# A decoder block with gathered experts: the first gate exponent and two value steps between the last key scores, one V row summed by VectorE

**Trace summary.** The page is one execution under the profiler, slowest core; times in us unless marked ns, Lnnn a source line. Parts: engine busy times, 40 slices in busy tenths (PEclk is TensorE's granted clock), DMA queues, the critical chain, the costliest instruction groups (busy, mean ns, idle before and its releaser), DMA issues.

```text
span 954.8 us, 9746 instructions
## 1 busy us (share of the span) xinstructions
PE 797.7 (84%) x2912; PEld 440.5 (46%) x2912; DVE 651.7 (68%) x1691; ACT 412.5 (43%) x1159; POOL 279.5 (29%) x262
## 2 busy tenths in 40 slices
PE   3999999999887988878787789788687777777785
PEld 2444678889853544445454356333232222222222
DVE  5532459966478979796757786876967667586755
ACT  3211313241256886642334544556534344443433
POOL 0000000000133534554333434534363342534330
PEclk9899899979999999999999999998899999999999
DMA  9975226772199999999999999999999999999993
GB/s 368 420 318 229 89 86 244 293 309 127 44 363 419 409 421 420 377 422 418 419 419 419 420 417 421 421 421 422 421 423 419 422 422 421 421 422 421 421 421 151
DMA packets 47619, 342.31 MB, mean 359 GB/s; under 512 B 5392, under 2 KB 6608, under 8 KB 11088
## 3 DMA queue, kind: packets, MB, share of 16 engines
q0 software_dynamic: 37152, 268.45, 68.0%
q1 hardware_dynamic: 9968, 72.79, 19.1%
q10 hardware_dynamic: 448, 0.46, 0.2%
HBM read 340.64 MB, written 1.05 MB: 358 GB/s over the span
## 4 chain that ended last, share of the span: by engine, by line
DMA 44%; PE 34%; DVE 10%; ACT 6%; issue 4%; POOL 2%; SPq 1%; DVEq 0%
DMA extra<-in_uv,arena 21%; DMA arena<-in_uv,arena 19%; PE banks L764 10%; PE banks L532 5%; PE banks L498 4%; DMA extra<-in_w_ada 3%; PE banks L734 2%; PE banks L704 2%; DVE extra L1648 2%; PE banks L715 2%; DVE arena L1648 2%; POOL extra L877 2%; PE banks L484 1%; PE banks L589 1%; ACT extra L1127 1%
## 5 line engine op out<-in xcount | busy, mean ns | idle before, releaser
L877 POOL DMA_INDIRECT extra<-in_uv,arena x138 | 147.6, 1070 | 474.8 <-DVE arena L1696 258.6
L764 PE MATMUL banks<-extra 128*128 128x512 f32 x500 | 242.6, 617 | 50.7 <-ACT extra L1127 50.6
L764 PE MATMUL banks<-arena,extra 128*128 128x512 f32 x304 | 157.4, 648 | 50.4 <-ACT extra L1127 50.4
L1117 ACT ACTIVATE arena<-arena 128x1 f32<-128x1 f32 x256 | 51.6, 201 | 308.2 <-DVE arena L1648 307.6
L764 PEld LDWEIGHTS banks<-extra 128*128 128x128 f32 x500 | 88.2, 191 | 184.4 <-ACT extra L1127 105.7
L1648 DVE CUSTOM_DVE_ANT_0 extra<-extra 128x1024 f32<-128x1024 f32 x80 | 97.5, 1225 | 35.6 <-DMA extra<-in_uv,arena 34.5
L764 PEld LDWEIGHTS banks<-arena,extra 128*128 128x128 f32 x304 | 55.4, 199 | 139.5 <-ACT extra L1127 92.8
L877 POOL DMA_INDIRECT arena<-in_uv,arena x78 | 86.0, 1102 | 115.4 <-PE banks L764 64.2
L1648 DVE CUSTOM_DVE_ANT_0 extra<-extra,arena 128x1024 f32<-128x1024 f32 x60 | 73.4, 1225 | 44.9 <-DMA extra<-in_uv,arena 44.2
L1127 ACT ACTIVATE extra<-tab,arena 128x128 f32<-128x128 f32 x235 | 94.3, 401 | 7.7
L764 PE MATMUL banks<-ring,extra 128*128 128x512 f32 x136 | 66.6, 614 | 19.9 <-ACT extra L1127 19.9
(11 more groups left out here) (276 smaller groups left out, 1080.1 us busy)
## 6 DMA issues: line engine op xcount, KB each, us to landing
arena<-in_w_late SPq DMA_DIRECT2D x24, 512.0 KB, 8.3
arena<-in_w_ada SPq DMA_DIRECT2D x5, 2048.0 KB, 8.6
arena<-in_w_in SPq DMA_DIRECT2D x4, 2048.0 KB, 21.4
extra<-in_w_gate SPq DMA_DIRECT2D x3, 2048.0 KB, 9.0
extra<-in_w_ada SPq DMA_DIRECT2D x3, 2048.0 KB, 9.0
arena<-in_w_ada SPq DMA_DIRECT2D x4, 1024.0 KB, 11.6
extra<-in_w_ada SPq DMA_DIRECT2D x4, 1024.0 KB, 27.6
extra<-in_w_br SPq DMA_DIRECT2D x2, 2048.0 KB, 14.9
```

The source lines that it names most:

```text
L764: last = nc.tensor.matmul(acc[tt][:, half * 512:(half + 1) * 512], diag[i % DIAGS], uv_slot[SLOT[v]][:, D + half * 512:D + (half + 1) * 51 ...
L877: nc.gpsimd.indirect_dma_start(uv_slot[SLOT[g]], None, A["uv"], bass.IndirectOffsetOnAxis(ap=expert[:, g:g + 1], axis=0)).then_inc(uv_in[S ...
L1117: link(nc.scalar.activation(gel[:, v:v + 1], dots[:, v:v + 1], ACT.Gelu))
```

**Timings so far.**

| | before |
|---|---|
| median of 3 runs (lowest to highest) | 958.55 us (956.85 to 958.88) |
| the profiled execution's own time | 956.58 us |
| its span in the profile | 954.8 us |
| mean granted TensorE clock | 0.959 |
| busy: TensorE / VectorE / ScalarE / GpSimd | 84% / 68% / 43% / 29% |
| DMA: moved, mean rate | 342.31 MB, 359 GB/s |
| DMA shares of the chain of work that ended last | 44% (TensorE 34%, VectorE 10%) |

**Reference program.**

```python
def peer_ffn(h, wq, subkeys, u, v):
    q = (xf @ wq).reshape(T, PEER_HEADS, 2, PEER_HALF)
    s_sub = jnp.einsum("thcd,hcnd->thcn", q, subkeys)
    s_half, i_half = lax.top_k(s_sub, PEER_TOPK)
    ...
    top_s, top_p = lax.top_k(cand, PEER_TOPK)
    eidx = jnp.take_along_axis(cidx, top_p, axis=-1)
    gate = jax.nn.softmax(top_s, axis=-1)
    def one_chunk(args):
        ue = u[ec]
        ve = v[ec]
        act = jax.nn.gelu(jnp.einsum("cd,chkd->chk", xc, ue), approximate=False)
        return jnp.einsum("chk,chkd->cd", gc * act, ve)
# then x = x + g2 * peer_ffn(h), and a final RMSNorm
```

**Modification.** It has two parts. At the front, ScalarE raises the first gates' exponent after m = 4 rather than m = 6 (its table is brought in earlier by a small Exp after the first score copy), and the first two diagonals and value steps are put among the queries and scores of the last heads; for that the score banks and the bank of the h2 rows are swapped so that `acc[0]` is free. At the end, step 254 (the last but one) no longer goes through a diagonal and TensorE: VectorE multiplies its V row by its amount and by `g2row` and adds it to `x1row[1]`.

```diff
-ON_PE = [v for v in range(STEPS) if v not in ON_DVE]
+ON_PE = [v for v in range(STEPS) if v not in ON_DVE and v != STEPS - 2]
...
+EARLY_STEPS = 2
...
-        score_bank = [[BB[2], BB[3]], [BB[1], BB[2]]]
+        score_bank = [[BB[1], BB[2]], [BB[1], BB[2]]]
...  TensorE, in the loop over m
                 if m >= 2:
                     head_scores(0, m - 1)
+                if m > KT - EARLY_STEPS:
+                    value_step(m - 1 - KT + EARLY_STEPS)
                 if m == 3:
-                    rows(BB[1], h2, 0).then_inc(h2row_done, 1)
+                    rows(BB[3], h2, 0).then_inc(h2row_done, 1)
...  TensorE, in the loop over steps
-                if g - 1 in PE_NO:
+                if g - 1 in PE_NO and g - 1 >= EARLY_STEPS:
                     value_step(g - 1)
...  ScalarE
-                nc.scalar.activation(h2row[tt], BB[1 - tt][:, :], ACT.Copy).then_inc(h2row_out, 1)
+                nc.scalar.activation(h2row[tt], (BB[3], BB[0])[tt][:, :], ACT.Copy).then_inc(h2row_out, 1)
...  ScalarE, diagonal(v)
+                if v == LAST[0]:
+                    nc.scalar.activation(amount[:, v:v + 1], gel[:, v:v + 1], ACT.Copy, scale=weight[:, v:v + 1]).then_inc(last_amount, 1)
+                    return
...  ScalarE, in the loop over m
             query_copy(0, 0)
             head_copy(0, 0)
+            nc.scalar.activation(small[:, 9:10], eps[:, 0:1], ACT.Exp)
             for m in range(1, KT + 1):
...
-                if m == 6:
+                if m == 4:
                     gate_exponent(0)
                     nc.scalar.activation(small[:, 9:10], eps[:, 0:1], ACT.Gelu)
+                if m >= KT - EARLY_STEPS:
+                    if m < KT:
+                        diagonal(m - KT + EARLY_STEPS)
...  ScalarE, in the loop over steps
-                diagonal(g)
+                if g >= EARLY_STEPS:
+                    diagonal(g)
...  VectorE, after the loop over steps
+            v = LAST[0]
+            row = uv_slot[SLOT[v]][:, D:2 * D]
+            dve.wait_ge(last_amount, 1)
+            dve.wait_ge(uv_in[SLOT[v]], 16 * (USE[v] + 1))
+            dve.wait_ge(g2row_out, 1)
+            dve.wait_ge(x1row_out, TT)
+            link(V.scalar_tensor_tensor(row, row, amount[:, v:v + 1], g2row, ALU.mult, ALU.mult))
+            link(V.tensor_tensor(x1row[1], x1row[1], row, ALU.add))
```

More of the change, by code:

```diff
@@ L381, in build @@
         g2_ready = sem("g2_ready")
-        first_half_done, last_ready = sem("first_half_done"), sem("last_ready")
+        first_half_done, last_ready, last_amount = sem("first_half_done"), sem("last_ready"), sem("last_amount")
         last_u = [sem(f"last_u{i}") for i in range(len(LAST))]
@@ L1101, in _ @@
                 shift2(0, k)
[L1102 to L1110, removed]
-                if m == 6:
-                    gate_exponent(0)
-                    nc.scalar.activation(small[:, 9:10], eps[:, 0:1], ACT.Gelu)
             def diagonal(v):
@@ L1131, in out_square @@
                 nc.scalar.activation(square[:, lo:hi], x2[tt][:, lo:hi], ACT.Square, accum_out=ssum[:, n:n + 1]).then_inc(sq3_ready, 1)
+            query_copy(0, 0)
+            head_copy(0, 0)
+            nc.scalar.activation(small[:, 9:10], eps[:, 0:1], ACT.Exp)
+            for m in range(1, KT + 1):
+                if m < KT:
+                    query_copy(0, m)
+                if m >= 2:
+                    head_copy(0, m - 1)
+                if m == 3:
+                    h2row_copy(0)
+                if m == 4:
+                    gate_exponent(0)
+                    nc.scalar.activation(small[:, 9:10], eps[:, 0:1], ACT.Gelu)
+                if m >= KT - EARLY_STEPS:
+                    if m < KT:
+                        diagonal(m - KT + EARLY_STEPS)
             for g in range(STEPS):
                 b, i = divmod(g, BLOCK)
-                diagonal(g)
+                if g >= EARLY_STEPS:
+                    diagonal(g)
                 if g - BEHIND in UNIT_AT:
```

**Effect.** Run time stayed within half a per cent, down by 0.47%.

With the change the kernel takes 950.71 us (median of 14 runs, 947.66 to 955.72) against 956.11 us for the kernel before in 14 runs on the same chip (952.12 to 958.88). The ratio is 0.9953, with a 95% interval of 0.9933 to 0.9973: about 4.5 us less, between 2.6 and 6.4. It is not the quotient of the medians, which lie 5.4 us apart; the means of the 14 runs (951.60 and 956.12 us) are 4.5 us apart.

What follows compares the result with a forecast made beforehand. From the first gathers on the DMA engines were taken to bound the kernel, so only their holes and the tail count: 2.2 us (hole) + 0.6 us (tail) = 2.8 us, giving 955.8 us, range 954.2 to 958.0.

Steps and rivals of the forecast that it cites:

- the tail: After the last dot product: one step less on TensorE, VectorE's new passes set the close at 946.0 instead of 946.61, 0.6 us won.
- the rest of the stream: Gathers outside the gap at 278 to 282 us: DMA engines full, so no more than 2.2 us can be gained.
- the hole: Gap in the gather stream at 278 to 282 us, DMA shares 0.43 and 0.46; closing it gives 2.2 us.
- the dot products stood behind the exponent: Front: VectorE idled 4.99 us for the gate exponent, begun with a table load at 270.00; two rounds earlier removes the idling.
- the eighth gather would come about 5 us earlier: Front: gather needing step 0's slot, issued at 279.09 before; step 0's matmuls can end near 274, before the stream runs dry.
- two passes of VectorE: End: passes over 1,024 columns, estimated at 1.23 us each, behind the dot ending at 943.47, setting the new start at 946.0.
- The way to slower that was named: First two diagonals hold ScalarE and TensorE behind late rows, last but one V row late: about 960.6 us; slower, chance 0.06.

**Why the prediction was right or wrong.**

**The cause of the outcome.** The kernel became 0.47% faster (0.9953, interval 0.9933 to 0.9973) because the first gates' exponent was moved up, which keeps the stream of expert gathers from running dry. With the exponent moved up alone, without early value steps and with the old tail, it took 952.08 us against 955.14 us (0.9949, 0.9929 to 0.9969), a gain of the size of the whole change's. With the whole change, but the eighth gather held back until the third value step, 0.9988 (0.9964 to 1.0012) was left, which cannot be told from no gain.

**What bounds the kernel.** The forecast said that only holes in the DMA stream and the tail behind it can change the end. That held for a large hole: with the eighth gather held until six value steps were done, the stream lost 9.0 us, the last dot product came 7.1 us later behind the first gather, and the time rose by about 8 us against the change. The forecast also took the rest of the stream to be full, which it was not quite: from 40 to 146 us behind the first gather the kernel before moved 408 GB/s, not 420.

**How the hole closes.** The forecast said that the dot products stood behind the exponent and that the eighth gather would come about 5 us earlier. The mechanism held: VectorE's wait for the exponent fell from 4.99 to 0.45 us. The gather moved by only 3.3 us (279.09 to 275.79), since the first value step, which started at 273.53 behind the last query's matmuls, ended near 275.5 and not near 274. That was early enough. The forecast did not see that half of these 3.3 us are pace. In the kernel before TensorE waited 1.29 and 1.43 us for ScalarE just ahead of its first value step, and its granted clock was then 0.50 (276 to 278 us); the eighth gather came 3.92 us behind the start of that step. With the change TensorE did not wait, the clock was 1.00, and the distance was 2.26 us. That the waits brought the clock down is read from these two profiles; no run tests it alone. In the kernel before, the exponent came with a table load of 1.28 us, and the next function with another; both stood on ScalarE ahead of the copy and the diagonal that TensorE waited for. The Trainium skill, page "ScalarE: Activation LUTs", section "What ACT_TABLE_LOAD costs", gives about 1283 ns for one load; this trace agrees (the 28 loads ahead of the Gelu in the kernel before took 1283 ns on average). The two early value steps, which the forecast did not separate, brought nothing measurable: the eighth gather follows the first by 17.05 us without them and by 16.83 us with them (at different clocks around the first gather, 1.00 and 0.83).

**The step that failed: the size of the hole.** The forecast took 2.2 us and said that more cannot come from it. Two things were wrong with that.

- It was counted by DMA shares. A share near 1 says that the DMA engines have packets in work, not that they move bytes at full rate: from 284 to 286 us the share was 0.97 and the rate 332 GB/s. By bytes the hole of the same profile cost 3.5 us between 278 and 290 us; with the change the loss there is zero.
- It was taken as fixed. In a run with the same front (the tail part alone was added) the clock around the first gather was 0.81 instead of 1.00, the exponent came 1.9 us later behind the first gather, and the stream lost 3.3 us by shares and 4.5 by bytes. The exponent behind the sixth query ties the hole to TensorE's clock; this is argued from the profiles. With the exponent moved up, the eighth gather follows the first by 16.8 to 17.1 us in three traces, two of them at a clock of 0.81 and 0.83 around the first gather.

Measured, the front part alone gave 4.2 us (0.9956, 0.9929 to 0.9984). The traces account for part of it. By bytes, the hole cost 3.4, 3.0 and 4.5 us in the three profiles with the old front and nothing in the three with the exponent moved up and the hole closed. Some 1.4 us of this are given back: from 40 to 146 us behind the first gather the latter move 399 to 402 GB/s and the former 403 to 408. At the last dot product, counted from the first gather, 1.7 us are left (means of 682.6 and 684.3). That lies inside the interval of the front part alone, 1.5 to 6.8 us, but the whole change and the exponent alone gave at least 2.6 (0.5 of it in the tail) and 3.0 us by theirs. The rest lies ahead of the first gather, where nothing was changed that leads to it, or in the choice of the profiled runs. That stays open.

**Why the first pair of profiles shows less.** Only 0.9 us separate the two profiles, 0.48 of them in the tail. The dot product of step 46 started 2.36 us earlier (388.77 and 391.13 us), that of step 94 only 0.29 us earlier (532.04 and 532.33). Part of what the closed hole gave is lost again in the stream: from 40 to 146 us behind the first gather the profiled run of the change moved 399 GB/s and that of the kernel before 408, which is 2.3 us of traffic at 420 GB/s, at the same mean clock of 0.97. What slowed the stream there is not shown. The profiled run of the change was also the longest of its 14.

**The tail.** The forecast wanted 0.6 us, limited by two passes of VectorE. The distance from the last dot product to the close fell from 4.37 to 3.89 us: 0.48 us. The multiplication took 1.28 us and not 1.23, and it began 0.08 us behind the end of the dot product. With the tail part alone the time was 0.9990 (0.9962 to 1.0018), so in the times it cannot be told from nothing.

**Sum and range.** 2.8 us were forecast from 958.55 us; the ratio of that, 0.9971, lies just inside the measured interval, but the measured 950.71 us lies outside the range of 954.2 to 958.0. Of the miss of 5.1 us, 2.4 come from the starting point (the kernel before fell from 958.55 us in three runs to 956.11 us in 14), and the remaining 2.7 from the size of the gain (5.4 us by the medians), of which the hole is the part that the traces show. The way to slower that was named, early diagonals that hold ScalarE and TensorE, did not come about: neither of the two kernels with early diagonals and the hole closed was slower than before.

**What to carry to other kernels.**

In a kernel bound by a stream of gathers, look for the place where the stream first waits for a slot to come free, and follow that wait back to what stands in program order ahead of the first consumer; here one activation of 0.2 us, placed two rounds late with its table loads, was worth about 0.45%. See also what that wait does to the engine that frees the slot: here TensorE waited, too, and then ran at half its clock. Size a hole by bytes moved and not by the DMA share, over the recovery behind it as well, and in more than one profile. When untouched stretches vary by more than the gain, line the traces up at a common event such as the first gather.

**What the runs showed of the hardware.**

- The chain of work up to the first gather is the same in all eight profiles (five of them have banks swapped in it, and TensorE's waits there are the same), yet the first gather was issued between 248.60 and 260.84 us. TensorE, which is busy for most of that stretch, had a granted clock of 0.90 from 100 to 150 us and of 0.77 from 200 to 230 us in the profile before (first gather at 259.00), and of 1.00 in both in the profile of the exponent alone (248.60).
- In the kernel before TensorE stood idle for 1.29 and 1.43 us, with 0.49 us of matmuls between, and from 276 to 278 us its granted clock was 0.50; it was 1.00 again from 279 us on, with TensorE busy in matmuls since 275.17. With the change it had no such wait, and the clock was 1.00 from 266 to 284 us. With the exponent moved up alone it idled once, for 1.43 us, and the clock stayed at 1.00.
- After a hole the DMA share is back at 0.97 to 0.99 while the rate is 332 and 365 GB/s for some 4 us; in the unbroken stream the same stretches move 414 and 418 GB/s.
- Runs of the kernel with the change lay between 947.66 and 955.72 us. The longer ones tended to have the lower mean granted clock, though 0.957 stands with 950.12 as well as with 955.72 us: with the change, the two runs at a clock of 0.953 took 954.80 and 955.31 us, the two at 0.966 and 0.967 took 948.43 and 950.15 us. The runs of the kernel with the change, of its front part alone and of the exponent alone had a mean clock of 0.962, those of the kernel before 0.959; whether the change raises the clock or that is chance was not tried.
